# Order of work in the setup stage of a two-block network kernel: x before the parameters, squares added in pairs on GpSimd, the modulation shared with ScalarE

### What is the reference?

```python
sh1, sc1, g1, sh2, sc2, g2 = [m[:, None, :] for m in modulation(c, w_ada[l], b_ada[l])]     # silu(c) @ w_ada + b_ada
csh1, csc1, cg1, csh2, csc2, cg2 = modulation(c_ctx, w_ada[l], b_ada[l])
h_lat = rms_norm(x, norm1_g[l]) * (1.0 + sc1) + sh1
h_ctx = rms_norm(ctx, norm1_g[l]) * (1.0 + csc1) + csh1
mix_lat, mix_ctx = token_mixer(h_lat, h_ctx, w_in[l], b_in[l], ...)
```

### What does the change do?

x and ctx are turned, copied and squared first, the parameters second. SyncE issues the first w_ada block after x and ahead of its half of the small parameter loads. GpSimd adds the squares of two tiles in place, so that four matmuls with ones make the sum instead of eight, and this sum now precedes the first row of the modulation. VectorE copies the latent half of x out before the sum's mean. The last step is shared: VectorE modulates tiles 0 to 4, ScalarE tiles 5 to 7.

```diff
@@ sync
                     sp.dma_start(xin[:, i, :], src).then_inc(xl, 16)
+                ring.send(sp, 1)
                 for tile, row, m, v in pieces[1::2]:
                     sp.dma_start(rows[row:row + m, tile, :], v).then_inc(pars, 16)
                 ring.send(sp, self.ends["mod"])
@@ gpsimd
+                for k in range(0, KT, 2):
+                    pool.wait_ge(squared, k + 2)
+                    pool.tensor_tensor(sq[:, k, :], sq[:, k, :], sq[:, k + 1, :], ALU.add).then_inc(paired, 1)
                 pool.wait_ge(tables, 16)
                 pool.tensor_copy(self.k_sel12, sel_in)
@@ tensor
                 pe.wait_ge(ident_in, 16)
-                pe.wait_ge(pars, 16 * len(pieces))
-                for i in range(PAR_TILES):
-                    if i >= 2:
-                        pe.wait_ge(par_c, i - 1)
-                    m = P if i < PAR_TILES - 1 else last_rows
-                    pe.transpose(ps[:, i % 2, 0:m], rows[0:m, i, :], self.ident[0:m, 0:m]).then_inc(par_t, 1)
                 pe.wait_ge(xl, 64)
                 for k in range(KT):
...
                     ins.then_inc(x_t, 1)
+                pe.wait_ge(pars, 16 * len(pieces))
+                for i in range(PAR_TILES):
+                    if i >= 2:
+                        pe.wait_ge(par_c, i - 1)
+                    m = P if i < PAR_TILES - 1 else last_rows
+                    pe.transpose(ps[:, i % 2, 0:m], rows[0:m, i, :], self.ident[0:m, 0:m]).then_inc(par_t, 1)
+                pe.wait_ge(par_c, PAR_TILES)
+                pe.wait_ge(ones_set, 1)
+                for k in range(0, KT, 2):
+                    pe.wait_ge(paired, k // 2 + 1)
+                    ins = pe.matmul(ps[:, 0, :], self.ones, sq[:, k, :], start=k == 0, stop=k == KT - 2)
+                ins.then_inc(summed, 1)
                 pe.wait_ge(silud, 1)
                 self.mod_rows_step(pe)
-                pe.wait_ge(par_c, PAR_TILES)
-                pe.wait_ge(ones_set, 1)
-                for k in range(KT):
-                    pe.wait_ge(squared, k + 1)
-                    ins = pe.matmul(ps[:, 0, :], self.ones, sq[:, k, :], start=k == 0, stop=k == KT - 1)
-                ins.then_inc(summed, 1)
                 for m in range(3):
@@ scalar
+                for k in range(KT):
+                    act.wait_ge(x_c, k + 1)
+                    act.activation(sq[:, k, :], raw[:, k, :], ACT.Square).then_inc(squared, 1)
                 act.wait_ge(inputs_set, 6)
                 act.activation(lb, one_lb, ACT.Sigmoid).then_inc(sigmoids, 1)
                 act.activation(sig, self.silu_c[:, :, :, 0:2], ACT.Sigmoid).then_inc(sigmoids, 1)
-                for k in range(KT):
-                    act.wait_ge(x_c, k + 1)
-                    act.activation(sq[:, k, :], raw[:, k, :], ACT.Square).then_inc(squared, 1)
-                self.mod_keep_step(act, 0)
                 act.wait_ge(meaned, 1)
                 act.activation(rstd, rstd, ACT.Sqrt).then_inc(rooted, 1)
-                for m in range(1, 4):
+                for m in range(4):
                     self.mod_keep_step(act, m)
+                act.wait_ge(steps, 4)
+                for k in range(5, KT):
+                    for v, (a, b) in enumerate(((CTX, TOK), (0, CTX))):
+                        act.activation(self.hT[:, k, a:b], self.hT[:, k, a:b], ACT.Identity, scale=self.gain1[:, k, v:v + 1],
+                                       bias=self.mod1[:, k, v:v + 1])
@@ vector
+                for k in range(KT):
+                    dve.wait_ge(x_t, k + 1)
+                    dve.tensor_copy(raw[:, k, :], ps[:, 2 + k % 4, :]).then_inc(x_c, 1)
                 for i in range(PAR_TILES):
                     dve.wait_ge(par_t, i + 1)
...
                 dve.tensor_scalar(one_lb, lb, -1.0, 1.0, ALU.mult, ALU.add)
-                for k in range(KT):
-                    dve.wait_ge(x_t, k + 1)
-                    dve.tensor_copy(raw[:, k, :], ps[:, 2 + k % 4, :]).then_inc(x_c, 1)
+                dve.wait_ge(x_c, KT)
+                dve.tensor_copy(self.xT, raw[:, :, CTX:TOK])
                 dve.wait_ge(summed, 1)
                 dve.tensor_scalar(rstd, ps[:, 0, :], 1.0 / D, EPS, ALU.mult, ALU.add).then_inc(meaned, 1)
-                dve.wait_ge(x_c, KT)
-                dve.tensor_copy(self.xT, raw[:, :, CTX:TOK])
                 dve.wait_ge(rooted, 1)
...
-                self.modulate(dve, self.hT, self.gain1, self.mod1)
+                self.modulate(dve, self.hT, self.gain1, self.mod1, 5)
@@ modulate
-        for k in range(KT):
+        for k in range(n):
```

More of the change, by code:

```diff
@@ L360, in setup @@
         squared, summed, meaned, rooted, steps = S("squared"), S("summed"), S("meaned"), S("rooted"), S("h_steps")
+        paired = S("squares_paired")
         self.mod_open(S, A, 4)
@@ L632, in gain, with modulate @@
                                         ALU.add, ALU.mult)
-    def modulate(self, dve, h, gain, mod):
-        for k in range(KT):
+    def modulate(self, dve, h, gain, mod, n):
+        for k in range(n):
             for v, (a, b) in enumerate(((CTX, TOK), (0, CTX))):
```

### What does the profiler show before the change?

How to read it: one execution, slowest core, us unless ns; L and a number is a source line. 1 busy time by engine, 2 the same in 40 slices (tenths; PEclk the granted TensorE clock), 3 DMA queues, 4 the chain that set the end, 5 groups by cost and what they waited for, 6 DMA issues and landing times. The chain is left out here.

```text
span 2438.2 us, 26705 instructions
## 1 busy us (share of the span) xinstructions
PE 2105.0 (86%) x10920; PEld 1368.5 (56%) x10920; DVE 814.2 (33%) x1730; ACT 356.8 (15%) x595; POOL 127.7 (5%) x184
## 2 busy tenths in 40 slices
PE   6988998995899968888888679779999699888885
PEld 3477467643788854555455344556888654444543
DVE  4267168286643121111111224666111222111102
ACT  1123123001210021111111211102110211000001
POOL 0004004100000000000000010014000000000000
PEclk9999999996999979999999889989999779888888
DMA  8240340321175439999999811200434579999994
GB/s 313 104 173 3 114 173 1 113 104 69 55 287 210 144 137 429 429 430 430 430 430 429 349 39 55 84 0 12 141 118 155 221 324 429 428 428 428 428 428 179
DMA packets 112075, 564.15 MB, mean 231 GB/s; under 512 B 11037, under 2 KB 17889, under 8 KB 86885
## 3 DMA queue, kind: packets, MB, share of 16 engines
q1 hardware_dynamic: 111566, 562.56, 57.1%
q10 hardware_dynamic: 407, 0.13, 0.0%
HBM read 561.62 MB, written 1.05 MB: 231 GB/s over the span
## 5 line engine op out<-in xcount | busy, mean ns | idle before, releaser
L652 PE MATMUL ps<-arena 128*128 128x256 f32 (+1 forms) x2880 | 823.8, 447 | 42.5 <-PEq L336 15.4
L652 PEld LDWEIGHTS ps<-arena 128*128 128x128 f32 x2880 | 551.7, 193 | 305.4 <-issue 244.2
L2519 PE MATMUL ps<-arena 128*32 128x512 f32 x1024 | 138.2, 662 | 32.6 <-DMA arena<-in_w_e_up 28.5
L1700 PE MATMUL ps<-arena 128*32 128x512 f32 x1024 | 124.5, 602 | 9.2 <-issue 9.0
L1742 PE MATMUL ps<-arena 128*128 128x256 f32 x512 | 129.5, 409 | 0.7 <-ACT arena L1790 0.7
L592 DVE SCALAR_TENSOR_TENSOR arena<-arena 128x512 f32<-128x512 f32 x168 | 123.8, 751 | 4.6
L1742 PEld LDWEIGHTS ps<-arena 128*128 128x128 f32 x512 | 102.8, 206 | 16.6 <-ACT arena L1790 1.6
L2519 PEld LDWEIGHTS ps<-arena 128*32 128x32 f32 x1024 | 29.1, 115 | 120.1 <-issue 86.8
L1733 PE MATMUL ps<-arena 128*32 128x512 f32 x512 | 68.2, 603 | 31.9 <-ACT arena L1790 22.6
L2585 PE MATMUL ps<-arena 128*128 128x256 f32 x256 | 82.0, 490 | 0.7 <-ACT arena L2644 0.7
L2575 PE MATMUL ps<-arena 128*32 128x512 f32 x512 | 67.1, 637 | 14.3 <-DMA arena<-in_w_e_down 7.2
(11 more groups left out here) (404 smaller groups left out, 2324.4 us busy)
## 6 DMA issues: line engine op xcount, KB each, us to landing
arena<-in_w_gate SPq DMA_DIRECT2D x34, 2048.0 KB, 25.0
arena<-in_w_in SPq DMA_DIRECT2D x33, 2048.0 KB, 7.7
arena<-in_w_up SPq DMA_DIRECT2D x33, 2048.0 KB, 27.0
arena<-in_w_down SPq DMA_DIRECT2D x32, 2048.0 KB, 22.7
arena<-in_w_e_gate SPq DMA_DIRECT2D x32, 2048.0 KB, 29.2
arena<-in_w_e_up SPq DMA_DIRECT2D x32, 2048.0 KB, 25.3
arena<-in_w_e_down SPq DMA_DIRECT2D x32, 2048.0 KB, 32.4
arena<-in_w_ada SPq DMA_DIRECT2D x12, 2048.0 KB, 9.0
```

The costliest lines, as they stand in the source:

```text
L652: ins = pe.matmul(self.ps[:, n % NBANK, 0:cols], lhsT(w, k), rhs(w, k), start=k == 0, stop=k == kt - 1)
L1700: ins = pe.matmul(ps[q * CAP:(q + 1) * CAP, bank, :], x[:, 2 * q + i, :], mat(b, w)[:, 2 * q + i, :], start=i == 0, stop=i == 1, skip_grou ...
L2519: ins = pe.matmul(ps[q * CAP:(q + 1) * CAP, n, :], xe[e // pair % 2][:, 4 * h + q, e % pair * CAP:(e % pair + 1) * CAP], mat(b)[:, q, n * ...
```

### How long did it take before?

| what | value |
|---|---|
| three timed runs | 2432.44, 2438.97, 2440.29 us (median 2438.97) |
| the profiled execution, its time and its span | 2439.99 us, 2438.2 us |
| busy share of TensorE, VectorE, ScalarE, GpSimd | 86%, 33%, 15%, 5% |
| data moved, mean rate | 564.15 MB, 231 GB/s |
| first matmul of the stage after setup | 46.67 us after the start |
| GpSimd addition of 128x128 float32 (L957, a later stage) | 549 ns, mean of 112 |

### Faster or slower?

Run time stayed within half a per cent, down by 0.23%.

| what | before | after |
|---|---|---|
| median of 20 runs, us | 2438.44 | 2432.07 |
| lowest and highest of 20 | 2432.44, 2442.74 | 2426.84, 2436.71 |
| span of the profiled execution, us | 2438.2 | 2429.8 |
| first matmul of the stage after setup, us | 46.67 | 43.17 |

The ratio of after to before is 0.9977, with a 95% interval of 0.9969 to 0.9985: by the interval 3.7 to 7.6 us less, about 5.6 us by the ratio (6.4 by the two medians), and within 0.3% of before.

A forecast was written before the change was run, and what follows sets the result against it. Setup was taken as bound by the modulation rows, then the last modulation step, before the next stage's barrier. Earlier rows (3.5 us) plus sharing (2.0 us) gave 5.5 us off 2438 us: 2433.5 us expected, between 2427 and 2440.

The forecast's parts named there:

- the clock: Next stage's start: TensorE's granted clock is 0.93 over 33 us; shorter idling might give back 2 us, none counted.
- The sharing: Last modulation step of setup: DVE keeps 10 of 16 operations, 3.3 of 5.26 us, saving another 2.0 us.
- The term for the new order: Modulation rows in setup: an earlier sum brings mod_add near 35.5 instead of 39.05 us, saving 3.5 us.
- The parameters: Setup loads: parameters arrive near 15 us, behind a weight block, while x is already turned and squared.
- The clock inside setup: Sum of squares in setup: half of the summing matmuls remain, so it ends near 20.5 us, against 29.
- The ring: Weight-block loads in setup: queue full all along, 406 GB/s even at the end; last row's block lands near 31.5 us.
- The two caps: End of setup: the k_sel cast, ending at 40.5 us, and the first w_in block, near 40 us, cap the gain.
- The way to the other side: Setup: late small loads or slow GpSimd additions start rows 6 us later; setup ends near 47 us, kernel about 2440 us.

### Why was the prediction right in its total and wrong in its largest step?

The time was forecast as 2433.5 us, 5.5 us less than before, by 3.5 us from an earlier end of the modulation rows and 2.0 us from sharing the last step, with nothing counted for the clock. Measured were 2432.07 us and a ratio of 0.9977 (0.9969 to 0.9985), about 5.6 us. The sum agrees; its terms do not, so that it comes out so close is luck: the rows gave far less, and what stood for nothing in the sum, an earlier cast and shorter stages behind setup, made it up.

**The main cause: setup ends 3.5 to 3.7 us earlier.** The next stage's first matmul came at 43.17 and 43.57 us in two executions of the changed kernel, at 46.67 and 47.27 us in two of the old one. Two parts make this up. The last step, gain and shift applied to x and ctx, is shared with ScalarE and 1.94 us shorter (3.32 against 5.26 us). And it begins 1.6 to 1.8 us earlier, since the gain product ahead of it (the scale of the modulation times the norm's gain) ends at 39.00 and 39.39 instead of 40.57 and 41.17 us; in every profile it ended with the cast of the constants k_sel on GpSimd.

**The sharing was sized rightly.** 2.0 us were forecast. With the sharing alone put into the old kernel, the stretch from mod_add (the addition that waits for the last modulation row) to the first matmul shrank from 7.62 to 5.68 us, and the kernel took 0.9985 (0.9973 to 0.9997) of its old time.

**The term for the new order failed: 3.5 us forecast at mod_add, 1.0 found.** Mean of two executions each, mod_add came at 38.34 against 39.35 us. With the new order alone, the last step not shared, it came at 37.62 us, 1.4 us earlier, and the first matmul 2.1 us earlier. The forecast was a sum of squares ending near 20.5 us and a last weight block landing near 31.5 us. They were 24.3 and 34.06 us. Three things were missed:

- The parameters. The forecast had them at 15 us; behind the 2 MB block they were waited for until 17.48 us. With the block put back behind them the sum started at 17.32 instead of 19.04 us.
- The clock inside setup. The eight passes of the sum took 5.26 us, at a granted clock of 0.71 from 19.4 to 24.2 us; with that block put back they took 3.70 us at 1.00. The forecast priced them at full clock.
- The ring. A fourth block can be requested only when the first modulation row has freed its slot, and that row now stands behind the sum. The request moved from 21.71 to 26.26 us, the loads ran dry near 27 us, and the last row waited for the block. The forecast said that the queue is full all along; it had been, in the old order.

Mending one of these by itself gives nothing. With the first row put back ahead of the sum, the block landed at 32.1 us, but the last row still started at 34.11 us, behind TensorE's own list. With the parameters ahead of the block, the first row started 3.3 us earlier, but the last one waited for its block, ran at half clock, and the next stage began at 42.94 us. TensorE's list and the chain of weight blocks are about equally long here.

**The two caps.** The forecast named the cast and the first w_in block as caps of the gain, and gave neither a term in its sum. The cast did cap. In all nine profiles the gain product ended 0.02 to 0.04 us after it, and the distance from the cast's end to the first matmul is that of the last step, 6.1 us on VectorE alone and 4.2 us shared:

| kernel | cast ends, us | gain product ends, us | next stage's first matmul, us | from the cast's end, us |
|---|---|---|---|---|
| before, two executions | 40.54, 41.15 | 40.57, 41.17 | 46.67, 47.27 | 6.13, 6.12 |
| the new order alone | 38.44 | 38.47 | 44.59 | 6.15 |
| the sharing alone | 41.29 | 41.32 | 45.48 | 4.19 |
| after, two executions | 38.96, 39.36 | 39.00, 39.39 | 43.17, 43.57 | 4.21, 4.21 |
| after, first row ahead of the sum | 39.31 | 39.34 | 43.51 | 4.20 |
| after, idle time of TensorE filled | 39.70 | 39.73 | 43.91 | 4.21 |
| after, block behind the parameters | 38.73 | 38.76 | 42.94 | 4.21 |

In the kernel before, VectorE's product of x and the root, the gain product, and the line of the gain product, which runs once more in a later stage:

```profile
34.16 4.42 DVE L481 TENSOR_TENSOR arena<-arena 128x4096 f32<-128x4096 f32 x1
...
39.27 1.30 DVE L631 SCALAR_TENSOR_TENSOR arena<-arena 128x16 f32<-128x16 f32 x1
```

```profile
L631 DVE SCALAR_TENSOR_TENSOR arena<-arena x2: 172/738/1303, 39.3 to 1396.8; 128x16 f32<-128x16 f32 x2
```

The gain product takes 0.17 us in the later stage, where it waits for nothing, 1.30 us behind the cast in the old kernel and still 0.64 us in the changed one. By that, an estimate from these rows, the cast held it back by 1.1 us before and by 0.5 us after. The cast ended earlier, 38.96 instead of 40.54 us, although it began later, 36.86 instead of 35.69 us: VectorE's product of x and the root, which it had run beside until 38.58 us, was over at 33.54 us, since the sum came earlier, and the cast alone took 2.10 instead of 4.85 us. No run left the cast out, so how far setup would shorten without it is not shown.

The block nearly capped: requested at 28.98 us, it landed 13.9 us later, at 42.9 us, 0.3 us ahead of the first matmul that needs it. In the old kernel it landed at 42.2 us, 4.5 us ahead. A setup shorter by another microsecond would have gained little in this order of loads, as far as these rows tell.

**The stages behind setup made up for the rest.** The forecast counted nothing there. Of the 5.6 us the ratio leaves about 2 for them, and its interval anything from 0 to 4. In the profiles both attention stages were shorter in both executions of the changed kernel, 192.0 and 192.3, then 191.9 and 192.3 us, against 194.9 and 194.7, then 195.9 and 194.9 us. One part of it is seen at the start of the first of them. TensorE idles at the end of setup, from 38.1 to 43.1 us now and from 39.0 to 46.6 us before, and starts the next stage at half clock: by the spacing of its first matmuls, until about 46 us now and until about 51.6 us before, 3 against 5 us of the stage, so about 1 us less is lost. That the idle time causes the start at half clock is shown: with idle time filled by four matmuls the granted clock of the first 3.1 us was 1.00 instead of 0.52, and the first stage fell from 192.0 to 190.6 us. The Trainium skill, page "TensorE: Matmul & The Clock Gate", section "Part 1: The HAM clock gate (the "warmup" mystery)", says that an idle TensorE is held at half rate; the granted clock of 0.52 against 1.00 in these first 3.1 us agrees. That the shorter idle time makes the half-clock start shorter is not shown: with the first row ahead of the sum TensorE idled 5.4 us instead of 5.1, and half clock lasted 5 us all the same.

The other part, some 4 to 5 us in the profiled executions, stays open. It is not set by the end of setup alone: with the first row ahead of the sum, setup ended at the same point and the stages took 195.1 and 194.8 us. It is also not all in the measured gain: setup's 3.5 and the stages' 5.3 us would be 8.8 us, and the interval of the 20 runs ends at 7.6 us. The last 2000 us were 2002.3 us in one profiled execution of the changed kernel and 1998.9 us in the other, and 2001.9 and 1998.9 us in those of the old one, so executions differ by as much. The timed runs of the old kernel are uneven too: three of its 20 took 2432.4 to 2432.7 us, the other 17 2436.3 us or more. Only profiled executions show their stages, so whether those three had short stages is not known.

**The way to the other side** (rows 6 us later by late parameters or slow additions) was not met: the parameters cost about 1.7 us, and GpSimd's additions, estimated at 1.5 to 2.2 us, took 1.27 us each and ended at 19.35 us, beside the sum and not ahead of it.

### What carries over to other kernels?

When work is moved ahead of the instruction that frees a ring slot, follow the slot: its next load moves by as much, and an always full queue can run dry. Where two paths end at the same instruction, mending one moves nothing, so price each path of a forecast to its end, a named cap above all (here the cast on GpSimd, at whose end the gain product ended in all nine profiles), and look for the gain in what comes behind the join: here the shared last step paid 1.94 of its 2.0 us. A total that agrees proves no term; compare stage by stage, also the stages that were not touched.

### What did the runs show of the hardware?

The cast on GpSimd and VectorE's operations with two inputs from SBUF took turns. The cast took 2.10 us where VectorE was idle. Where the product of x and the root (a tensor_tensor of 4.4 us) was under way when the cast began, the cast took 4.29 to 5.92 us and ended 1.96 to 1.97 us after that product, in four profiles; in the old kernel at 40.54 us behind a product that ended at 38.58. The gain product, begun beside the cast, took 0.30 to 1.86 us and ended 0.02 to 0.04 us after it in all nine profiles, against 0.17 us in a later stage with no cast beside it. With the idle time filled, the gain product began at 37.87 us beside a cast from 37.60 to 39.70 us and ended at 39.73 us. The Trainium skill, page "SBUF — State Buffer", section "SBUF: two separate sides", says that the two engines share one pair of ports as an exclusive lock, held for the whole instruction by whichever starts first, and these ends agree with it.

TensorE can drop to half clock in work that it runs without a pause. The matmuls added at the end of setup started right behind the last turns and still took 5.38 us for eight passes, at a granted clock of 0.70 over the stretch; 3.70 us is what eight such passes took in the sum of another run, at a granted clock of 1.00. What had gone before were the two-column matmuls of the last turns, 1.94 us of them.

The time of one kernel moved by 10 us between its runs (2426.84 to 2436.71), nearly three times what setup gained, which is why only the stages of the trace could tell the terms apart.
